# A transformer layer on one core: when the first tile's half rows of V are fetched, and how many dense blocks of V are multiplied ahead for it

**Profile.** The page is one execution under the profiler, slowest core; times in us unless marked ns, Lnnn a source line. Parts: engine busy times, 40 slices in busy tenths (PEclk is TensorE's granted clock), DMA queues, the critical chain, the costliest instruction groups (busy, mean ns, idle before and its releaser), DMA issues.

```text
span 2205.3 us, 15638 instructions
## 1 busy us (share of the span) xinstructions
PE 1738.8 (79%) x4869; PEld 851.7 (39%) x4869; DVE 1488.6 (67%) x2505; ACT 429.2 (19%) x993; POOL 603.3 (27%) x692
## 2 busy tenths in 40 slices
PE   5999999999999676676746714544556999999997
PEld 3444454444445344422212312222223554444442
DVE  5788556715114799955557499999998776555554
ACT  3111121123202333510111022222222630000000
POOL 4322121100000422211122134444443234434441
PEclk9999999999999655589888956777778999999999
DMA  9999969955987877899987979999998899999998
GB/s 343 367 381 397 369 241 370 381 189 212 363 308 273 360 278 267 300 369 385 357 348 317 378 286 401 398 402 400 401 401 357 306 352 398 392 385 388 390 397 326
DMA packets 183662, 768.08 MB, mean 348 GB/s; under 512 B 19584, under 2 KB 26080, under 8 KB 141468
## 3 DMA queue, kind: packets, MB, share of 16 engines
q0 software_dynamic: 92160, 503.36, 58.1%
q1 hardware_dynamic: 89524, 262.87, 32.8%
q10 hardware_dynamic: 1896, 0.86, 0.1%
HBM read 764.89 MB, written 2.13 MB: 348 GB/s over the span
## 4 chain that ended last, share of the span: by engine, by line
PE 51%; DVE 26%; DMA 19%; issue 3%; ACT 1%; POOL 1%; DVEq 0%; SPq 0%; ACTq 0%
PE PS L1725 19%; DVE arena L2309 16%; PE PS L1161 14%; PE PS L1617 9%; DMA arena<-in_ada_w_dram 5%; DMA arena<-in_peer_w_q_dram 4%; DMA arena<-in_w_out_dram 3%; DMA arena<-in_w_branch_nsa_dram 2%; DMA arena<-in_w_branch_mla_dram 1%; DMA arena<-in_peer_v_dram 1%; PE PS L1708 1%; DMA arena<-in_peer_u_dram,arena 1%; PE PS L1585 1%; DVE arena L1816 1%; PE PS L1223 1%
## 5 line engine op out<-in xcount | busy, mean ns | idle before, releaser
L2309 DVE CUSTOM_DVE_ANT_0 arena<-arena,PS 128x2048 f32<-128x2048 f32 x240 | 538.4, 2280 | 3.7 <-DVE topi L2180 2.9
L651 POOL DMA_INDIRECT arena<-in_peer_u_dram,arena x256 | 253.4, 990 | 839.5 <-DVE dots L2309 592.3
L1725 PE MATMUL PS<-arena 128*128 128x512 f32 x1024 | 447.7, 595 | 5.9 <-DMA arena<-in_peer_v_dram 5.8
L1617 PE MATMUL PS<-arena 128*128 128x512 f32 x688 | 326.1, 621 | 89.0 <-DMA arena<-in_peer_w_q_dram 35.8
L1161 PE MATMUL PS<-arena 128*128 128x512 f32 x720 | 320.8, 596 | 1.4 <-ACT arena L751 1.4
L1725 PEld LDWEIGHTS PS<-arena 128*128 128x128 f32 x1024 | 192.5, 191 | 243.4 <-issue 229.2
L1708 PE MATMUL PS<-arena 128*128 128x128 f32 x512 | 93.3, 343 | 216.2 <-ACT arena L1094 216.2
L2354 DVE SCALAR_TENSOR_TENSOR PS<-arena,mod_rows_sb,PS 128x1024 f32<-128x1024 f32 x127 | 163.6, 1288 | 126.4 <-DMA arena<-in_peer_v_dram,mod_rows_sb 126.3
L1617 PEld LDWEIGHTS PS<-arena 128*128 128x128 f32 x688 | 128.1, 195 | 277.2 <-issue 144.1
L1161 PEld LDWEIGHTS PS<-arena 128*128 128x128 f32 x720 | 133.9, 191 | 150.4 <-issue 145.9
L1708 PEld LDWEIGHTS PS<-arena 128*128 128x128 f32 x512 | 83.3, 245 | 254.0 <-ACT arena L1094 242.6
(11 more groups left out here) (300 smaller groups left out, 1565.2 us busy)
## 6 DMA issues: line engine op xcount, KB each, us to landing
arena<-in_peer_v_dram SPq DMA_DIRECT2D x152, 512.0 KB, 6.7
arena<-in_ada_w_dram POOLq DMA_DIRECT2D x64, 1024.0 KB, 7.9
arena<-in_w_in_dram SPq DMA_DIRECT2D x112, 512.0 KB, 8.1
arena<-in_ada_w_dram POOLq DMA_DIRECT2D x64, 512.0 KB, 12.6
arena<-in_w_out_dram SPq DMA_DIRECT2D x64, 512.0 KB, 6.2
arena<-in_peer_w_q_dram SPq DMA_DIRECT2D x64, 512.0 KB, 8.0
arena<-in_w_branch_nsa_dram SPq DMA_DIRECT2D x32, 512.0 KB, 8.3
arena<-in_w_branch_mla_dram SPq DMA_DIRECT2D x32, 512.0 KB, 7.5
```

Of the source, the lines that this page charges most:

```text
L651: pool.indirect_dma_start(dst, None, tab, bass.IndirectOffsetOnAxis(ap=idx, axis=0)).then_inc(landed, 16)
L1617: ins = nc.tensor.matmul(PS[:, 4 + a % 2 * 2 + b, :], lhs[:, k, :], tile[:, b * NC:(b + 1) * NC], start=first, stop=last)
L1725: ins = nc.tensor.matmul(PS[:, 4 * t + k, :], A_T[t][:, j, :], Vblk[n % DRING][:, k * NC:(k + 1) * NC], start=(j == NB * t), stop=(j == (N ...
L2309: v.tensor_tensor_reduce(row, row, h, 1.0, 0.0, ALU.mult, ALU.add, dots[:, e:e + 1]).then_inc(u_free, 1)
```

**Timings so far.**

| | before |
|---|---|
| time, median of 3 | 2204.44 us |
| time of the profiled execution | 2207.1 us |
| its span | 2205.3 us |
| TensorE matmuls busy | 1738.8 us (79%) |
| VectorE busy | 1488.6 us (67%) |
| ScalarE busy | 429.2 us (19%) |
| GpSimd busy | 603.3 us (27%) |
| moved by DMA | 768.08 MB, mean 348 GB/s |
| of that, q0 (the queue of GpSimd's transfers, the gathers among them) | 503.36 MB |
| of that, q1 (loads issued by SyncE) | 262.87 MB |
| chain that ended last | TensorE 51%, VectorE 26%, DMA 19% |
| dots (VectorE) | 2.28 us each |
| V half row added (VectorE) | 1.29 us each |
| dense blocks of V loaded | 152 |

**Task.**

```python
act = jax.nn.gelu(jnp.einsum('cd,ced->ce', hs, u[es]))   # 128 rows of U per token, 2048 wide
return jnp.einsum('ce,ced->cd', gs * act, v[es])         # the same 128 rows of V, weighed and added
```

**Patch.**

- The first tile's half rows of V are all added on TensorE: rows 0 to 63 during its own dots (`v_slot` gives the slot; 5 buffers), rows 64 to 111 three to a step in steps 3 to 18 of the second tile's dots, rows 112 to 127 one to a step from step 19 on. Before, 64 were added on TensorE during the second tile's dots and 64 on VectorE after them; the second tile's 128 stay on VectorE.
- The first matrix is built in 16 steps instead of 32, two groups of 4 tokens in each.
- 32 dense blocks (`EARLY`) are multiplied for the first tile during the second tile's dots and right after; 24 more (`BESIDE`) as before while the second matrix is built. So 56 blocks instead of 24 are loaded twice, 184 loads instead of 152.
- The ring of U rows has 7 buffers instead of 8. `h2` is no longer copied to PSUM (`h2_across` goes); the dots read it from SBUF. The first tile's indices for V are computed with those for U.

```diff
-RING = 8
+RING = 7
 BATCH = 4
 CD = 1024
-V0RING, VRING, DRING = 6, 4, 6
...
-        Urow = [at(o, D) for o in (o_f, o_c, o_e, o_e + 8 * KW, o_a, o_a + 8 * KW, o_w + 13 * KW, o_w + 21 * KW)]
-        Vrow0 = [at(o, D - CD) for o in (o_g + 8 * KW, o_g + 12 * KW, o_f + 8 * KW, o_f + 12 * KW,
-                                                o_g + 24 * KW, o_g + 28 * KW)]
-        Vrow = [at(o, D - CD) for o in (o_a + 8 * KW, o_a + 12 * KW, o_w + 21 * KW, o_w + 25 * KW)]
+        Urow = [at(o, D) for o in (o_f, o_c, o_e, o_e + 8 * KW, o_a, o_a + 8 * KW, o_w + 13 * KW)]
+        v_ring_b = [o_w, o_w + 4 * KW, o_w + 8 * KW, o_w + 21 * KW, o_w + 25 * KW]
+        v_ring_c = [o_g + 8 * KW, o_g + 12 * KW, o_f + 8 * KW, o_f + 12 * KW, o_w + 21 * KW, o_w + 25 * KW]
+        v_ring_d = [o_a + 8 * KW, o_a + 12 * KW, o_w + 21 * KW, o_w + 25 * KW]
         Vblk = [at(o, CD) for o in (o_g + 8 * KW, o_g + 12 * KW, o_a, o_a + 4 * KW, o_w + 13 * KW, o_w + 17 * KW)]
+        Vblk_early = [at(o, CD) for o in (o_f + 8 * KW, o_f + 12 * KW, o_w + 21 * KW, o_w + 25 * KW)]
         diag = [at(o_e + 16 * KW + P * i, P) for i in range(4)]
...
-        V0_ROWS = ROWS // 2
-        NB = 24
+        V_B, V_C = ROWS // 2, 48
+        V_PLACE = ([(v_ring_b[n % 5], (0, 1, 2, 4, 5)[n % 5]) for n in range(V_B)] +
+                   [(v_ring_c[n % 6], n % 6) for n in range(V_C)] + [(v_ring_c[n % 2], n % 2) for n in range(ROWS - V_B - V_C)] +
+                   [(v_ring_d[n % 4], n % 4) for n in range(ROWS)])
+        Vrow = [at(o, D - CD) for o, k in V_PLACE]
+
+        def v_sem(n):
+            return v_in[V_PLACE[n][1]]
+
+        def v_landed(n):
+            return 16 * len([m for m in range(n + 1) if V_PLACE[m][1] == V_PLACE[n][1]])
+
+        def v_before(n):
+            return max([m for m in range(n) if V_PLACE[m][0] == V_PLACE[n][0] or V_PLACE[m][1] == V_PLACE[n][1]], default=-1) + 1
+
+        def v_slot(n):
+            return 14 + 3 * n // 2 if n < 32 else 62 + 2 * (n - 32)
+
+        def v_step(n):
+            return (n - V_B) // 3 + 3 if n < V_B + V_C else 19 + n - V_B - V_C
+
+        def v_issue(n):
+            if n < V_B:
+                return v_slot(n) + 1
+            k = n - V_B
+            return ROWS + RING + 4 + (4 * k // 3 if k < V_C else 64 + 4 * (k - V_C))
+        EARLY, BESIDE = 32, 24
+        NB = EARLY + BESIDE
         BLOCKS = [(j, (0,)) for j in range(NB)] + [(j, (0, 1)) for j in range(NB, NK)] + [(j, (1,)) for j in range(NB)]
 
+        def block_sem(n):
+            return early_in[n % 4] if n < EARLY else w_landed[(n - EARLY) % DRING]
+
         def block_landed(n):
 
-            return 16 * (len(range(n % DRING, W_BR + MIX, WSLOTS)) + len(range(n % DRING, MIX, W2SLOTS)) * (n % DRING < W2SLOTS) +
-                         n // DRING + 1)
-
+            if n < EARLY:
+                return 16 * (len(range(6 + n % 4, W_BR + MIX, WSLOTS)) * (n % 4 < 2) + n // 4 + 1)
+            d = n - EARLY
+            return 16 * (len(range(d % DRING, W_BR + MIX, WSLOTS)) + len(range(d % DRING, MIX, W2SLOTS)) * (d % DRING < W2SLOTS) +
+                         d // DRING + 1)
+
+        def block_place(n):
+            return Vblk_early[n % 4] if n < EARLY else Vblk[(n - EARLY) % DRING]
...
-            sp.wait_ge(u_free, 2 * ROWS - 24)
             for n, (j, tiles) in enumerate(BLOCKS):
-                if n < 2:
-                    sp.wait_ge(v_free, V0_ROWS)
-                elif n < DRING:
+                if n < 4:
+                    sp.wait_ge(v_free, V_B + V_C - 4 + n + 1)
+                elif n < EARLY:
+                    sp.wait_ge(d_used, n - 3)
+                elif n < EARLY + 2:
+                    sp.wait_ge(v_free, ROWS)
+                elif n < EARLY + DRING:
                     sp.wait_ge(u_free, 2 * ROWS)
                 else:
                     sp.wait_ge(d_used, n - DRING + 1)
-                sp.dma_start(Vblk[n % DRING], v_tab[j * P:(j + 1) * P, 0:CD]).then_inc(w_landed[n % DRING], 16)
+                sp.dma_start(block_place(n), v_tab[j * P:(j + 1) * P, 0:CD]).then_inc(block_sem(n), 16)
...
+            def v_row(n):
                 if n == 0:
+                    pool.wait_ge(w_used, W_BR + MIX)
+                elif n == V_B:
+                    pool.wait_ge(u_free, ROWS)
+                elif n == ROWS:
+                    pool.wait_ge(u_free, 2 * ROWS)
                     pool.wait_ge(rows_set, 5)
-                    pool.wait_ge(u_free, ROWS)
-                if n == 4:
-                    pool.wait_ge(h2ps_ready, 2)
-                if n >= V0RING:
-                    pool.wait_ge(v_free, n - V0RING + 1)
-                fetch(v_halves, Vrow0[n % V0RING], idx_v[0][:, n:n + 1], v_in[n % V0RING])
-
-            def v_row(n):
-                t, k = (0, V0_ROWS + n) if n < ROWS - V0_ROWS else (1, n - (ROWS - V0_ROWS))
-                if n == 0:
-                    pool.wait_ge(u_free, 2 * ROWS)
-                pool.wait_ge(v_free, V0_ROWS + n - VRING + 1)
-                if t and k == 0:
-                    pool.wait_ge(rows_set, 6)
-                fetch(v_halves, Vrow[n % VRING], idx_v[t][:, k:k + 1], v_in[n % VRING])
-
+                    pool.wait_ge(v_free, ROWS)
+                elif n == ROWS + 2:
+                    pool.wait_ge(d_used, EARLY)
+                if v_before(n):
+                    pool.wait_ge(v_free, v_before(n))
+                fetch(v_halves, Vrow[n], idx_v[n // ROWS][:, n % ROWS:n % ROWS + 1], v_sem(n))
...
             for i in range(2 * ROWS):
                 u_row(i)
-                if i >= ROWS + RING + 4 and i % 2 == 0:
-                    v0_row((i - ROWS - RING - 4) // 2)
-            for n in range((ROWS - RING - 4) // 2, V0_ROWS):
-                v0_row(n)
-            for n in range(2 * ROWS - V0_ROWS):
+                while n < ROWS and v_issue(n) <= i:
+                    v_row(n)
+                    n += 1
+            for n in range(n, 2 * ROWS):
                 v_row(n)
...
+            def v_diag(n):
+                act.wait_ge(coef_ready, n // BATCH + 1)
+                if n >= 4:
+                    act.wait_ge(v_free, n - 3)
+                nc.scalar.activation(diag[n % 4], ident[:, :], ACT.Copy, scale=coef_all[0][:, n:n + 1]).then_inc(diag_ready, 1)
...
+                    m = nb - PH * 4
+                    if 0 < m <= 16:
+                        hot_times(2 * m - 2)
+                        hot_times(2 * m - 1)
+                        a_kept(2 * m - 2)
+                        a_kept(2 * m - 1)
+                    for n in range(V_B, ROWS):
+                        if v_step(n) == m + 1:
+                            v_diag(n)
...
+            def v_row(n):
+                pe.wait_ge(v_sem(n), v_landed(n))
+                pe.wait_ge(diag_ready, n + 1)
+                for k in range(2):
+                    ins = nc.tensor.matmul(PS[:, 2 + k, :], diag[n % 4], Vrow[n][:, k * NC:(k + 1) * NC],
+                                           start=(n == 0), stop=(n == ROWS - 1), skip_group_check=True)
+                ins.then_inc(v_free, 1)
...
+                for n in range(V_B):
+                    if v_slot(n) == s:
+                        v_row(n)
...
-                if m:
-                    a_rows(m - 1)
-                for n in range(2 * (m - 3), 2 * (m - 2)):
-                    if n >= 0:
-                        v0_row(n)
-            a_rows(31)
-            for n in range(2 * 29, V0_ROWS):
-                v0_row(n)
+                if 0 < m <= 16:
+                    a_rows(2 * m - 2)
+                    a_rows(2 * m - 1)
+                for n in range(V_B, ROWS):
+                    if v_step(n) == m:
+                        v_row(n)
+                if m == 17:
+                    pe.wait_ge(a_out, 32)
+                if m >= 19:
+                    block_products(2 * (m - 19))
+                    block_products(2 * (m - 19) + 1)
+            for n in range(V_B, ROWS):
+                if v_step(n) >= 32:
+                    v_row(n)
+            for n in range(26, EARLY):
+                block_products(n)
             turn_stats(1)
-            pe.wait_ge(a_out, 32)
-            n = 0
+            n = EARLY
             for m in range(32, 64):
                 a_rows(m)
-                if (m - 31) * NB // 32 > n:
+                if EARLY + (m - 31) * BESIDE // 32 > n:
...
-                h = h2[0] if i < 16 else PS[:, 4 * t:4 * t + 4, :].rearrange("p a b -> p (a b)")
-                v.tensor_tensor_reduce(row, row, h, 1.0, 0.0, ALU.mult, ALU.add, dots[:, e:e + 1]).then_inc(u_free, 1)
+                v.tensor_tensor_reduce(row, row, h2[t], 1.0, 0.0, ALU.mult, ALU.add, dots[:, e:e + 1]).then_inc(u_free, 1)
...
-                    hots(nb - 4 * PH)
+                    if nb < 4 * PH + 16:
+                        hots(2 * (nb - 4 * PH))
+                        hots(2 * (nb - 4 * PH) + 1)
...
-            n = 0
+            n = ROWS
             for m in range(32, 64):
```

(75 more changed lines are left out.)

7 lines of the change are left out of this document (removed).

**Outcome.** The kernel now needs 0.86% more time.

The changed kernel takes 2222.17 us (median of 3 runs, 2221.86 to 2223.32) against 2204.44: the ratio is 1.0086, 95% interval 1.0059 to 1.0112, so it is slower by 0.6 to 1.1%. Its profiled execution has a span of 2220.3 us, against 2205.3.

A forecast was written before the change was run, and what follows sets the result against it. From the second tile's dots on, bytes and TensorE were taken to set the end in turn. The terms summed as 2204 - 60 + 43 + 25 = 2212 us, range 2172 to 2250.

The forecast's parts named there:

- C: about -60 forecast: After the second tile's dots: 128 recorded matmuls fewer take 55 us off TensorE, less traffic saves 5 us; about -60 us.
- The second step: After the second tile's dots: 64 half rows less traffic keeps blocks from arriving late, worth the 5 us wait.
- B: +43 forecast: Second tile's dots: early blocks loaded twice, 16.8 MB, +42 us at 401 GB/s; with the last six products about +43 us.
- A: +25 forecast: First tile's dots: some 17 half rows in the projection part cost about 22 us; with TensorE's waits +25 us.
- Dots from SBUF instead of PSUM change little: In the dots: reading h2 from SBUF instead of PSUM changes little; no time was booked in the sum.

**Why the prediction was right in its direction and range, and what in it was wrong.**

The forecast was 2212 us, in a range of 2172 to 2250, with a chance of 0.52 for slower; 2222.17 was measured against 2204.44, slower by 0.6 to 1.1%. The direction was right, and the change is 17.7 us where the sum had 8. The sum had three terms, for three stages: A, the first tile's 128 dots; B, the second tile's 128; C, all after them. All three came out within 2 us, and behind each of them is a mistake that another one made good: much of that closeness is luck.

**The main cause.** The change moves work out of C, which held both TensorE and the transfers at their limit, into A and B, which had little room: A grew from 580.2 to 606.8 us and B from 404.9 to 449.9, together 71.6 us, and C gave back only 58.8 (507.2 to 448.4). Taking each move away shows the bills. With no block multiplied ahead the kernel took 2236.79 us: the 32 blocks cost B 31.5 us and save C 48.5, so they pay. The rest of the change, the half rows of V in A, the first matrix in half the time and h2 in SBUF, costs 28.4 us in A and 13.5 in B and alone saves C only 10.3.

**C: about -60 forecast, -58.8 measured, with half the reason.** The forecast took 55 us from 128 products fewer on TensorE (104 of them left C, 45 us at 0.43 us each; the others had to be done in C still) and thought the 64 half rows worth the 5 us that TensorE waited for blocks. The second step failed. With the blocks ahead kept and the half rows left where they had been, the kernel took 2263.46 us and C 514.5: TensorE's work was 104 products shorter than before the change and the stage no shorter, because it moved 186 MB, as it had moved 185 MB before, and its transfers ran full (share 1.01 to 1.02 at 400 GB/s over 200 us of it, in the second half of which TensorE began to wait for blocks). With the half rows moved and no blocks ahead C took 496.9. So the half rows alone bought 10.3 us and the blocks alone none, both together 58.8: a stage with two limits at the same height. A wait of 5.8 us on the busier engine does not tell how far below it the other limit lies.

**B: +43 forecast, +45.0 measured, for half another reason.** The forecast was bytes, 16.8 MB at 401 GB/s, and a few us for the last six blocks' products. In the first 16 steps of B none of these loads is issued yet, and that half takes 233.8 us with 28 of the 32 left out and 233.9 with them. It grew by 22.8 us because VectorE, busy 201.7 of 211 us there already, builds two groups of the first matrix a step instead of one, 16 x 1.45 = 23.2 us more. The forecast had no term for that. It comes back in the second half only in part: with no block ahead that half fell from 193.8 to 184.1 us, at 404 GB/s, and not by 23. The bytes of the early blocks cost 27.1 us in that half (216.0 with their loads, 188.9 without 28 of the 32), at 417 GB/s with share 1.02; with neither loads nor products it was 31.9. So about 13 us for the uneven work and 27 to 32 for the blocks, and not 43 for the blocks. The blocks cost less than their bytes at 401 GB/s, in part because the rate of that half is 417 GB/s with them and 404 without, and because 2 of the 32 loads fall behind B.

**A: +25 forecast, +26.6 measured, by luck.** The forecast put some 17 of the 64 half rows into the projection part, 22 us at 400 GB/s, the others into the free transfer time of the attention part, and added a little for TensorE's order. The room in the attention part was there: the half of A up to the 57th dot took 222.7 us against 220.1. The projections' half grew from 360.1 to 384.1, but it got 34 half rows and not 17, which at the forecast's price would be 45 us. With 59 of the 64 fetches left out and all products kept that half took 366.5 us, so its fetches cost 17.6, less than half of that price: the half had run at 354 GB/s in the mean, not at the 376 of the window that the forecast looked at, and went up to 383. Half the number of rows and more than double the cost of one made good for each other.

**What the sum lacked.** "Dots from SBUF instead of PSUM change little" was put at nothing, and that step failed. Only the length of a dot had been looked at, 2.29 against 2.28 us, not GpSimd beside it: its fetch of a U row takes 1.70 us in B instead of 0.97. With h2 put back to PSUM for the second tile alone, the fetch takes 0.95 us, B is 4.2 us shorter and the kernel takes 2217.29 us. Put into the kernel before for the first tile alone, SBUF cost 2208.6 against 2203.81 us, a ratio of 1.002 (1.0004 to 1.0035). Together that is some 9 us, an estimate since the two were not run together. It lies inside the growth of A and B, where other terms came out cheaper, so it is not by itself the 10 us that the forecast was short: of those, 1.6 are A's, 2.0 B's, 1.2 C's, 2.3 lie before the first dot, and the rest is mostly that the profiled execution before was 2207.1 us long where the median is 2204.44. The Trainium skill, page "SBUF — State Buffer", section "SBUF: two separate sides", says that VectorE with two SBUF inputs and a GpSimd operation that reads SBUF exclude each other on a port pair they share. The trace agrees for GpSimd: with both inputs in SBUF 1 of B's 184 fetches lies wholly within a dot, and 106 of the 125 that meet one end 0.8 us after a dot's end; with one input in PSUM 87 lie within a dot.

**What stays open.** Of A's 26.6 us the fetches hold 15.2. Where neither fetches nor products of half rows are made in A, it still took 585.6 us, 5.4 more than before; those are h2 in SBUF, the ring of 7 buffers for U, or both, and in the kernel before h2 in SBUF alone made A 9.4 us longer in the slowest of seven executions. The 6.0 us between 585.6 and 591.6 are then the products, their coefficients and the five fetches that were left. All this is from single executions, which differ by some us of themselves. Nor was the matrix tried in even steps with the half rows kept, the whole change with h2 in PSUM for both tiles, or more than 4 buffers for the half rows in C.

**What to carry to other kernels.**

Where a stage holds two limits at the same height, expect little from a relief of one of them as long as the other stays (here 10.3 us and none, and 58.8 for the pair); the megabytes of a stage divided by the best rate seen nearby give the second limit even when hardly any engine waits for data. Before half of a transfer is booked into a free stretch, count in the order of issues how much of it falls there: here it was 34 half rows and not 17. Before work is moved to "another part of the same stage", look at who is busy in that part: 16 groups of 1.45 us moved into a half that VectorE filled cost 23 us there and came back as 10 in the other. And when an operand changes its memory, look at the neighbour engines' instruction lengths and not only at its own.

**What the runs showed that was not expected.**

- GpSimd's issue of one gather of 128 rows takes 0.95 to 1.01 us in the mean of a stage while VectorE multiplies SBUF by PSUM and 1.54 to 1.76 while it multiplies SBUF by SBUF, though VectorE's instruction itself lengthens only from 2.28 to 2.29 us. The mean is a mixture: 0.95 us for a gather that meets no such multiplication, 1.9 or 2.7 to 3.0 for most that do, until 0.8 us after the end of one. GpSimd's busy time went from 603.3 to 877.3 us over the kernel; since it mostly waits for free buffers, only some 9 us of that reached the end, by the estimate above.
- TensorE's granted clock in A rose from 0.76 to 0.91 of 2.4 GHz when 64 half rows were added on it (0.50, which is the lower level of 1.2 GHz, to 0.91 in the 60 us from 820 us on, with 43.0 and 47.3 us busy). It is the products that do it: up to the 57th dot the granted clock was 0.83 with the products made and the fetches left out, and 0.55 with neither. The 256 recorded products more that it made there cost few microseconds in that part: the half of A up to the 57th dot grew by 2.6 us with 112 of them in it.
